# Lower parts of split weights written in place, and a weight ring of 14 slots in place of 11

### Which function is being tuned?

```python
# x (1, 256, 1024) f32; layer 0: pooling mixer + dense SwiGLU (2816); layer 1: attention + top-2-of-8 experts (3584)
def swiglu(h, w_gate, w_up, w_down):
    return (jax.nn.silu(h @ w_gate) * (h @ w_up)) @ w_down

def moe_swiglu(h, w_router, w_gate, w_up, w_down):
    logits = (h @ w_router).astype(jnp.float32)
    top_val, top_idx = lax.top_k(logits, TOP_K)
    top_w = jax.nn.softmax(top_val, axis=-1)
    gates = jnp.sum(jax.nn.one_hot(top_idx, N_EXPERTS, dtype=jnp.float32) * top_w[..., None], axis=-2)
    out = jnp.zeros_like(h)
    for e in range(N_EXPERTS):
        out = out + gates[..., e:e + 1] * swiglu(h, w_gate[e], w_up[e], w_down[e])
    return out
```

### Which lines change?

VectorE writes the lower part of a split unit over the raw unit, through a second name of the same memory (`raw_lo`, `raw_extra_lo`, type fp32r). The three slots of `w_lo` go, and `raw` grows from 7 to 10, so that the experts' ring has 14 slots, used in turn. A slot with a split unit is now free when TensorE has used the unit (`unit_used`), where it was free with the lower part (`lo_ready`).

```diff
-RAW_SLOTS = 7
+RAW_SLOTS = 10
...
-EXPERT_RING = [*range(11), *range(10), *range(11), *range(9), 10]
-assert len(EXPERT_RING) == ROUND_UNITS
+EXPERT_RING = [j % (RAW_SLOTS + EXTRA_SLOTS) for j in range(ROUND_UNITS)]
+assert ROUND_UNITS % (RAW_SLOTS + EXTRA_SLOTS) == 0
...
+        with nc.sbuf_tensor("raw_lo", [P, RAW_SLOTS, UNIT], f32r) as raw_lo:
+            pass
         raw = sb("raw", [P, RAW_SLOTS, UNIT])
         w_hi = sb("w_hi", [P, SPLIT_SLOTS, UNIT], f32r)
-        w_lo = sb("w_lo", [P, SPLIT_SLOTS, UNIT], f32r)
...
+        with nc.sbuf_tensor("raw_extra_lo", [P, EXTRA_SLOTS, UNIT], f32r) as raw_extra_lo:
+            pass
         raw_extra = sb("raw_extra", [P, EXTRA_SLOTS, UNIT])
...
+        def lo_slot(s):
+            return raw_lo[:, s, :] if s < RAW_SLOTS else raw_extra_lo[:, s - RAW_SLOTS, :]
...
             def load(u, src, n):
                 if u >= RAW_SLOTS:
-                    sp.wait_ge(lo_ready, u - RAW_SLOTS + 1)
+                    sp.wait_ge(unit_used, u - RAW_SLOTS + 1)
...
                 if at < ROUND_UNITS:
-                    sp.wait_ge(lo_ready, p * ROUND_UNITS + (pair * ROUND_UNITS + MOE_U0 + at + 1))
+                    sp.wait_ge(unit_used, p * ROUND_UNITS + (pair * ROUND_UNITS + MOE_U0 + at + 1))
...
                 elif EXPERT_RING[j] < RAW_SLOTS:
-                    sp.wait_ge(lo_ready, MOE_U0 - RAW_SLOTS + EXPERT_RING[j] + 1)
+                    sp.wait_ge(unit_used, MOE_U0 - RAW_SLOTS + EXPERT_RING[j] + 1)
...
-                nc.vector.tensor_tensor(w_lo[:, slot, :], raw_slot(source), w_hi[:, slot, :].bitcast(f32),
+                nc.vector.tensor_tensor(lo_slot(source), raw_slot(source), w_hi[:, slot, :].bitcast(f32),
                                         ALU.subtract).then_inc(lo_ready, 1)
...
-                return part(w_hi, s, n), part(w_lo, s, n)
+                return part(w_hi, s, n), blocks_of(lo_slot(slot_of(u)), n)
...
-                return part(w_hi, s, n), part(w_lo, s, n)
+                return part(w_hi, s, n), blocks_of(lo_slot(moe_slot(j)), n)
```

### What did one profiled run look like?

How to read it: one execution, slowest core, us unless ns; L and a number is a source line. 1 busy time by engine, 2 the same in 40 slices (tenths; PEclk the granted TensorE clock), 3 DMA queues, 4 the chain that set the end, 5 groups by cost and what they waited for, 6 DMA issues and landing times.

```text
span 1329.1 us, 17417 instructions
## 1 busy us (share of the span) xinstructions
PE 1236.6 (93%) x6640; PEld 894.9 (67%) x6640; DVE 708.0 (53%) x798; ACT 553.9 (42%) x524; POOL 104.2 (8%) x110
## 2 busy tenths in 40 slices
PE   8899999899897999997899999889999979999985
PEld 8799998788786888532588843368883337887332
DVE  5744444656557888300598810078871027885103
ACT  4433343455523777100577700077750026774001
POOL 0000000000000600010040010031001005000101
PEclk9899999999898999999899999999999999999998
DMA  9955555452253899899999999999999999999994
GB/s 305 289 187 174 184 190 173 113 160 96 96 173 128 315 377 371 329 407 402 390 394 393 404 340 410 398 390 394 395 409 363 405 397 393 394 398 374 393 402 176
DMA packets 175640, 414.66 MB, mean 312 GB/s; under 512 B 8704, under 2 KB 48640, under 8 KB 175488
## 3 DMA queue, kind: packets, MB, share of 16 engines
q1 hardware_dynamic: 174608, 409.79, 83.4%
q0 software_dynamic: 960, 3.80, 0.9%
HBM read 412.52 MB, written 1.05 MB: 311 GB/s over the span
## 4 chain that ended last, share of the span: by engine, by line
PE 76%; DMA 12%; DVE 5%; SPq 3%; issue 2%; ACT 2%; DVEq 0%; ACTq 0%
PE bank L1164 19%; PE bank L1166 19%; PE bank L1165 19%; PE bank L1440 9%; DMA raw<-in_moe_w_gate 6%; DMA raw_extra<-in_moe_w_down 5%; PE bank L1453 3%; SPq L435 2%; PE bank L1398 1%; PE bank L1248 1%; DVE w_lo L729 1%; PE bank L1501 1%; ACT w_hi L490 1%; DMA raw<-in_pool_w 1%; PE bank L1346 1%
## 5 line engine op out<-in xcount | busy, mean ns | idle before, releaser
L729 DVE TENSOR_TENSOR w_lo<-raw,w_hi 128x2048 fp32r<-128x2048 f32 x162 | 369.5, 2293 | 142.2 <-ACT w_hi L490 142.0
L490 ACT ACTIVATE w_hi<-raw 128x2048 fp32r<-128x2048 f32 x162 | 310.0, 1916 | 215.9 <-PE bank L1166 144.5
L1164 PE MATMUL bank<-w_hi,h_hi 128*128 128x512 f32 (+1 forms) x848 | 302.9, 357 | 33.0 <-DVE h_lo L1079 14.4
L1166 PE MATMUL bank<-w_hi,h_lo 128*128 128x512 f32 (+1 forms) x848 | 297.3, 351 | 0.0
L1165 PE MATMUL bank<-w_lo,h_hi 128*128 128x512 f32 (+1 forms) x848 | 297.1, 350 | 0.0
L1164 PEld LDWEIGHTS bank<-w_hi,h_hi 128*128 128x128 f32 x848 | 165.4, 195 | 59.4 <-DVE w_lo L729 19.3
L1166 PEld LDWEIGHTS bank<-w_hi,h_lo 128*128 128x128 f32 x848 | 165.1, 195 | 20.4
L1165 PEld LDWEIGHTS bank<-w_lo,h_hi 128*128 128x128 f32 x848 | 165.6, 195 | 18.9
L1440 PE MATMUL bank<-raw,h_b 128*64 128x512 f32 (+1 forms) x864 | 166.5, 533 | 10.1 <-DMA raw<-in_moe_w_gate 6.4
L729 DVE TENSOR_TENSOR w_lo<-raw_extra,w_hi 128x2048 fp32r<-128x2048 f32 x56 | 131.7, 2358 | 18.0 <-ACT w_hi L490 18.0
L1440 PEld LDWEIGHTS bank<-raw,h_b 128*64 128x64 f32 x864 | 60.0, 137 | 107.8 <-issue 90.0
(11 more groups left out here) (227 smaller groups left out, 1171.5 us busy)
## 6 DMA issues: line engine op xcount, KB each, us to landing
raw<-in_moe_w_up SPq DMA_DIRECT2D x88, 1024.0 KB, 12.5
raw<-in_moe_w_gate SPq DMA_DIRECT2D x84, 1024.0 KB, 11.7
raw_extra<-in_moe_w_down SPq DMA_DIRECT2D x60, 1024.0 KB, 14.9
raw<-in_moe_w_down SPq DMA_DIRECT2D x52, 1024.0 KB, 13.6
raw_extra<-in_moe_w_gate SPq DMA_DIRECT2D x28, 1024.0 KB, 10.8
raw_extra<-in_moe_w_up SPq DMA_DIRECT2D x24, 1024.0 KB, 12.8
raw<-in_ffn_w_gate SPq DMA_DIRECT2D x11, 1024.0 KB, 5.8
raw<-in_ffn_w_up SPq DMA_DIRECT2D x11, 1024.0 KB, 5.4
```

The source lines that it names most:

```text
L490: nc.scalar.activation(w_hi[:, slot, :], raw_slot(source), ACT.Copy).then_inc(hi_ready, 1)
L729: nc.vector.tensor_tensor(w_lo[:, slot, :], raw_slot(source), w_hi[:, slot, :].bitcast(f32), ALU.subtract).then_inc(lo_ready, 1)
L1164: mm(out, a_hi, b_hi, start=first, stop=False)
L1166: return mm(out, a_lo, b_hi, start=False, stop=last)
```

### How long did it take before?

| | |
|---|---|
| median time | 1330.03 us |
| profiled execution | span 1329.1 us (its own time is within the three above) |
| PE, PEld, DVE, ACT, POOL busy | 93%, 67%, 53%, 42%, 8% |
| moved by DMA | 414.66 MB, mean 312 GB/s |
| chain that ended last | PE 76%, DMA 12%, DVE 5%, SPq 3%, issue 2%, ACT 2% |

### What did the forecast say?

From about 540 us on, weight transfers, not TensorE, were taken to bound the kernel. Four dips of 4.3, 3.3, 3.0 and 2.3 us made 13 us to win, forecasting 1317 us, range 1308 to 1325.

### What happened to the run time?

The edit saved 1.3% of the run time.

The changed kernel takes 1312.46 us (median of four runs, 1311.14 to 1313.06), against 1329.05 us for the kernel before in runs beside it: a ratio of 0.9866, 95% interval 0.9848 to 0.9884, so 16.6 us less. The profiled execution took 1312.32 us; its span is 1310.2 us against 1329.1.

What follows compares the result with a forecast made beforehand.

Steps and rivals of the forecast that it cites:

- The bound: From about 540 us on, weight transfers bind, not TensorE; at full rate a 1 MB unit takes about 2.6 us.
- No load released later: Expert ring: split units free slots later, but unit u-11's lower part already needed u-14 used, so no load is released later.
- The way to slower: Split half, VectorE 88% busy: a subtract 0.3 us slower could cost up to 50 us, giving 1367 us; chance of slower 0.03.
- The first pair: First step from split to unsplit half, at 540 us: the dip there loses 3.5 + 0.8 = 4.3 us.
- Before 540 us nothing is gained: Stretch up to 540 us: no gain, since TensorE hardly waits for weights there.
- the pause at 540 us: Transfers fall off where the first split half ends, DMA share 0.69 against 1.04; with 0.96 after it, 4.3 us lost.
- 3 x 2.6 = 7.9 us of cover: In unsplit units the ring reaches 14 ahead instead of 11, covering 7.9 us more without a release.
- The mechanism given for the pauses: Where split halves end: early releases with the lower part, then SyncE lacks slots until TensorE has used an unsplit unit.
- The 136.7 us of waits for unsplit units: SyncE's summed waits for slots that come free only when TensorE has used an unsplit unit.
- The later pairs: Second, third and fourth dips, where split halves end: 3.3, 3.0 and 2.3 us lost.
- one window and two slices: Second dip's profile window, 3.3 us; 33 us page slices at 363 and 374 GB/s against 400, 3.0 and 2.3 us.
- The sum: All four dips together: 13 us, all on the path that sets the end.

Runs made afterwards that it cites:

- run 14: Not a separate run: the changed kernel's ring runs 14 units ahead of TensorE, against 11 in the kernel before; 1312.46 us, 0.9866 of before.
- 11 ahead behind unsplit units: The changed kernel, but a load whose unit 11 places earlier is unsplit waits until TensorE has used that one: 1331.67 us, 1.0015 of before.

### Why was the prediction right, and where its sum was not?

The main cause: from the end of the first split half (547 us) the expert loop lasts as long as its transfers, and the change lets the ring of weight slots run 14 units of 1 MB ahead of TensorE, where it was 11. (A split unit is taken apart into a high and a lower part before TensorE uses it; an unsplit one goes to TensorE as it is. The first half of each pair of experts is split, the second is not.) Held to 11 ahead by one edited wait, with all else of the change in place, the kernel took 1331.8 us, 1.0009 of the time before (0.9993 to 1.0026); held to 12, 1322.4 us; with 14 it takes 1312.5 us, 0.9866 of before (0.9848 to 0.9884).

**The bound was right.** The prediction said that the weight transfers bind from 540 us on. After the change the two middle pairs last 221.2 and 221.1 us for 88.1 MB each, 398 GB/s, with the DMA share (the mean busy share of the DMA engines) at 1.03 or 1.04.

The Trainium skill's page "HBM Reference" (Specifications (TRN2)) puts a core that streams alone near 425 GB/s; the trace's best windows, at 410 GB/s, stay just under it, and 398 is the mean over both kinds of half. The page "Perfetto Trace Analysis" of the Trainium skill (Optimization Strategy) reads a gap that repeats on the engine that should be saturated as a sign that memory for the next tile may have run out. Here the trace agrees for the falls in the transfers at 770, 1000 and 1230 us, which all but went with three more slots. The one at 540 us stayed (DMA share 0.65, 0.69 before) while its pair ended 8.0 us sooner, so there the size of the gap did not tell what the memory was worth.

**No load released later: right.** The prediction argued that a later release with three more slots is never worse, and nothing in the trace got slower. The later release alone, written in place with the old ring of 11, was worse: 1339.5 us, 1.0074 of before.

**No cost on VectorE: right.** The way to slower was a subtract in place that takes 0.3 us more; it took 2304 ns against 2293.

**The first pair was mis-sized, and by the wrong step.** The prediction said "Before 540 us nothing is gained, since TensorE hardly waits for weights there", and priced the first pair by the pause at 540 us, 4.3 us. It won 8.0 us, and three units at 2.63 us each are 7.9. In the split half TensorE is the slower side: from 470 to 530 us both kernels move 376 GB/s, its pace, whatever the ring's size. But a larger full ring is further ahead. The 50th unit landed at 531.8 us in place of 540.3, and this lead of 8.5 us need not be moved once the transfers bind; the 62nd still landed 7.8 us sooner. TensorE not waiting before 540 us says nothing of that. The figure stood in the prediction, as 3 x 2.6 = 7.9 us of cover, but did not enter the sum. That it is moved data and not issued loads was shown by a kernel held to 8 ahead in the first expert, with as many units issued at the step into the unsplit half (55), fewer landed (49 in place of 54) and no pause there: it took 1318.7 us, and its first pair 8.6 us more than with 14 throughout. A pause costs as much as a missing lead: with 11 ahead behind unsplit units alone the 50th unit landed as early as with 14 (531.1 us), the transfers then fell to 12 GB/s from 540 to 550 us, the 62nd landed at 576.8 us as before the change, and the kernel took 1331.7 us.

**The mechanism given for the pauses was half right.** The prediction put them down to a long stretch in which no slot is released, after early releases. With 11 ahead, a stretch of 13.7 us and one of at most 6.2 us gave the same median (1331.67 and 1331.78 us), so by the medians the depth of the ring sets the loss. The 136.7 us of waits for unsplit units that the prediction gave as a sign of these stretches are in the main no such sign: without the pauses they are still 122.1 us, as a full ring makes SyncE wait for each release.

**The later pairs were priced a little too low.** They were priced at 3.3, 3.0 and 2.3 us by one window and two slices; they won 5.0, 3.6 and 2.3. Read over 760 to 800 us, where the rates before were 323 and 380 GB/s against a full 409, the second pause loses (409 - 323) x 20 / 409 + (409 - 380) x 20 / 409 = 5.6 us; a window of 10 us cut its end off, and for the two slices the rate to set them against in that half is 409 GB/s, not 400.

The sum was 13 us; the medians give 16.6 and the two traces 18.9. The time of 1312.46 us lies in the range of 1308 to 1325.

What stays open: why the slots' worth grows as it does in the later pairs. From 14 to 12 ahead cost 1 to 2 us a pair, and 11 ahead behind unsplit units cost 5.0, 4.7 and 3.1 us. Open too is why the time up to the first step into an unsplit half differs by up to 5.4 us between the traces.

### What carries over to other kernels?

Where a kernel goes from a stretch bound by compute to one bound by transfers, a slot more in the ring was worth about one whole unit of transfer time here (2.63 us), once, even though the compute engine hardly waited in the first stretch and the pause at the step stayed. That held for two units (5.8 us) and three (7.1 to 8.5 us). It holds only if the slot has been filled by then, and if the transfers do not pause behind the step for it. Where such stretches alternate, it also removes pauses until the transfers run through. From there on more slots should bring nothing in those rounds, as the 221.1 us a pair for 88.1 MB suggest; no run had more than 14. So price a deeper ring by what is moved before the bound changes, and not by the pauses in view alone. And if a buffer can be written over its source, ask what the freed memory buys, since in place alone, with 11 slots, the kernel was 0.7% slower.

### What did the runs show that was not expected?

Where the ring was full and TensorE the slower side, the time from issue to landing was short: from 470 to 530 us, where TensorE sets the pace, 5.4 us at the median in the changed kernel, and 16.3 us from 700 to 760 us, where the transfers bind. The two answers on SyncE's loads in those windows, in that order:

```profile
DMA to landing us min/median/max: 4.9/5.4/6.5
...
DMA to landing us min/median/max: 13.7/16.3/17.5
```

Here that time tells which side is the slower one, where the DMA share hardly does (1.02 and 1.04). In the kernel before it was 7.5 and 11.6 us.

The kernels held to 11 or 12 ahead throughout also spread more from run to run (1324.93 to 1334.43 us, and 1317.38 to 1329.47 us, ten runs each) than the one with 14 (1311.14 to 1313.06 us, four runs). The session of the changed kernel was another one, and the kernel before spread as much in theirs (1323.81 to 1337.44 us, 26 runs), so this is seen, not shown.
